# Four groups of the mix stage per interleaved expert-row dot instead of two, in a one-core hybrid decoder layer

**Trace summary.** How to read it: one execution, slowest core, us unless ns; L and a number is a source line. 1 busy time by engine, 2 the same in 40 slices (tenths; PEclk the granted TensorE clock), 3 DMA queues, 4 the chain that set the end, 5 groups by cost and what they waited for, 6 DMA issues and landing times.

```text
span 1975.2 us, 17251 instructions
## 1 busy us (share of the span) xinstructions
PE 1749.3 (89%) x6170; PEld 1115.3 (56%) x6170; DVE 1135.4 (57%) x2433; ACT 244.5 (12%) x601; POOL 697.2 (35%) x714
## 2 busy tenths in 40 slices
PE   6979899999999899999999993777999999999067
PEld 3454344343678488888888883666444444443033
DVE  0011233232120999999984558999666555567933
ACT  2002232223110102111111110000000000000023
POOL 0001233333000223343343446777645333445700
PEclk9979999999999999999999997666999999999589
DMA  6231110000544579999998998333999999999911
GB/s 200 75 117 54 32 33 22 22 11 0 178 131 152 189 262 348 370 359 380 354 374 328 409 409 345 107 107 107 383 409 409 409 409 409 409 409 408 409 48 43
DMA packets 131969, 475.53 MB, mean 241 GB/s; under 512 B 14715, under 2 KB 15739, under 8 KB 131884
## 3 DMA queue, kind: packets, MB, share of 16 engines
q0 software_dynamic: 73728, 268.47, 35.4%
q1 hardware_dynamic: 58156, 205.97, 28.1%
HBM read 471.19 MB, written 3.19 MB: 240 GB/s over the span
## 4 chain that ended last, share of the span: by engine, by line
PE 53%; DMA 27%; DVE 13%; POOL 4%; issue 2%; ACT 1%; SPq 0%; DVEq 0%; ACTq 0%; POOLq 0%
DMA arena<-in_v,eidx 20%; PE psum L1366 16%; PE psum L1215 6%; DMA arena<-in_u,eidx 6%; PE psum L1277 6%; PE psum L1113 5%; POOL arena L477 3%; PE psum L1193 3%; PE psum L1326 3%; PE psum L1237 3%; PE psum L1249 3%; PE psum L1165 2%; DVE arena L951 2%; DVE arena L1006 2%; DVE arena L1009 2%
## 5 line engine op out<-in xcount | busy, mean ns | idle before, releaser
L1366 PE MATMUL psum<-arena 128*128 128x256 f32 x2048 | 442.5, 379 | 0.7 <-ACT arena L589 0.7
L1384 PE MATMUL psum<-arena 128*128 128x512 f32 x1024 | 440.4, 593 | 2.1 <-DMA arena<-in_vd 1.4
L477 POOL DMA_INDIRECT arena<-in_u,eidx x256 | 247.2, 965 | 517.2 <-DVE dots L951 292.3
L973 DVE SCALAR_TENSOR_TENSOR arena<-arena,wts 128x1024 f32<-128x1024 f32 x254 | 325.5, 1285 | 172.7 <-DMA arena<-in_v,eidx 172.6
L1366 PEld LDWEIGHTS psum<-arena 128*128 128x128 f32 x2048 | 389.3, 190 | 53.4 <-ACT arena L589 0.9
L477 POOL DMA_INDIRECT arena<-in_v,eidx x256 | 252.7, 987 | 250.0 <-DVE arena L973 223.0
L951 DVE CUSTOM_DVE_ANT_0 arena<-psum,arena 128x1024 f32<-128x1024 f32 x256 | 304.4, 1221 | 59.8 <-DMA arena<-in_u,eidx 57.8
L1384 PEld LDWEIGHTS psum<-arena 128*128 128x128 f32 x1024 | 194.4, 190 | 246.8 <-issue 242.8
L458 POOL TENSOR_SCALAR arena<-arena 128x256 f32<-128x256 f32 (+4 forms) x128 | 105.9, 846 | 376.5 <-DVE arena L747 245.0
L1377 PE MATMUL psum<-arena 128*128 128x128 f32 x512 | 111.2, 387 | 74.6 <-POOL arena L487 29.4
L1377 PEld LDWEIGHTS psum<-arena 128*128 128x128 f32 x512 | 97.2, 284 | 88.9 <-DVE arena L1009 54.4
(11 more groups left out here) (167 smaller groups left out, 1351.2 us busy)
## 6 DMA issues: line engine op xcount, KB each, us to landing
arena<-in_ut SPq DMA_DIRECT2D x128, 512.0 KB, 6.8
arena<-in_vd SPq DMA_DIRECT2D x128, 512.0 KB, 6.8
arena<-in_wpack SPq DMA_DIRECT2D x105, 512.0 KB, 3.6
arena<-in_u,eidx POOLq DMA_INDIRECT x256, 9.2
arena<-in_v,eidx POOLq DMA_INDIRECT x256, 14.7
arena<-in_w_pg SPq DMA_DIRECT2D x8, 512.0 KB, 9.0
arena<-in_x SPq DMA_DIRECT2D x4, 512.0 KB, 4.9
arena<-bias_rows SPq DMA_DIRECT2D x8, 256.0 KB, 5.6
```

The source lines that it names most:

```text
L477: G.indirect_dma_start(out=slots[n % SLOTS], out_offset=None, in_=a["v"] if values else a["u"], in_offset=bass.IndirectOffsetOnAxis(ap=eid ...
L973: V.scalar_tensor_tensor(to, row, w, to, ALU.mult, ALU.add).then_inc(row_used, 1)
L1366: last = T.matmul(ps[6 + c % 2][:, 0:DT], u[:, k * P:(k + 1) * P], h2T1[:, k, :], start=(k == 0), stop=(k == KC - 1))
L1384: last = T.matmul(ps[BANK + 2 * t + h], mixed[:, c, t * P:(t + 1) * P], stream[:, c % SRING, h * HALF:(h + 1) * HALF], start=(c == 0), sto ...
```

**Starting point.**

- time, median of 3: 1975.43 us (1971.85 to 1976.98)
- the profiled execution: time, span: 1976.98 us, 1975.2 us
- TensorE busy, mean granted clock: 1749.3 us (89%), 0.931
- VectorE busy: 1135.4 us (57%)
- GpSimd busy: 697.2 us (35%)
- moved by DMA: 475.53 MB, mean 241 GB/s
- chain that ended last: PE 53%, DMA 27%, DVE 13%, POOL 4%

**Reference program.**

```python
v1, i1 = lax.top_k(s1, 16); v2, i2 = lax.top_k(s2, 16)       # scores against 128 keys each, 8 heads
cand = (v1[..., :, None] + v2[..., None, :]).reshape(B, S, 8, 256)
cidx = (i1[..., :, None] * 128 + i2[..., None, :]).reshape(B, S, 8, 256)
sc, pos = lax.top_k(cand, 16)
eidx = jnp.take_along_axis(cidx, pos, axis=-1)               # 128 experts of 16384 for each token
gate = jax.nn.softmax(sc, axis=-1)
act = jax.nn.gelu(jnp.einsum('td,thkd->thk', hx, u[ex]))     # one dot for each token and expert
y = jnp.einsum('thk,thkd->td', gx * act, v[ex])              # x = x + y
```

**Change tried.** The constant that sets how many groups go by for each interleaved dot, and each interleaved gather, goes from 2 to 4. The mix stage then holds 16 dots instead of 32; the dots behind it (`range(W_AT + WG // W_STEP, COLS)`) go from none to 16, and the gathers behind GpSimd's loop begin 16 rows earlier in the list.

```diff
 WGRP = 4
 WG = DT // WGRP
 W_AT = 96
-W_STEP = 2
+W_STEP = 4
 HT = 2 * P
```

**Estimate beforehand.** The prediction took the saturated gathers, ending last, as the bound: 20.5 us for 16 more rows less 13.5 us from the mix stage made 7 us slower, 1982.5 us, 8 in 10 between 1976.5 and 1988.5.

**Effect.** The changed kernel takes 1987.02 us (median of 3, 1985.88 to 1988.28) against 1975.43 us: 11.6 us slower, a ratio of the medians of 1.0059. The profiled execution took 1985.47 us, its span is 1983.6 us.

The account below looks back on a forecast made before the run.

Parts of the forecast that it names:

- What bounds the end: Behind the mix stage: the chain of waits into the tail ends on a gathered value row, not TensorE's value matmuls.
- The price of the rows: Behind the mix stage: 16 more rows at 409 GB/s cost 1.28 us apiece, 20.5 us in all.
- What the stage gives back: Mix stage: each pair of groups without its dot saves 0.7 to 1.2 us; sixteen save 11 to 19, likeliest 13.5.
- The step that failed: Mix stage: two groups with their dot take 4.94 us, 1.21 of it the dot, so without one 3.73.
- The loop through the buffers: Mix stage: one-hot, GpSimd's multiply, the group's matmuls and a handover hold a pair to about 4.25 us.
- The way to a faster time: Mix stage: whole dots freed, faster matmuls, gathers moving a little better give back 21 us or more; about 1974 us.
- the sign: Whole kernel: 7 us slower; slower by over 0.3% was given 0.58.

Follow-up runs that it names:

- the second trace of the changed kernel: The changed kernel run again with no edit, beside other runs on one chip: 1988.11 us, 12.0 us slower than the kernel before there.

**Why the prediction had the direction but not the size.**

The main cause: the change moved 16 gathered rows from a stage in which the DMA engines had time to spare (105 GB/s) into stretches where they had none (409 GB/s). There each row of 0.524 MB costs about 1.28 us, some 20 us in all, while the mix stage became only 10.6 us shorter. With the 16 rows and their dots left out and nothing else altered, the changed kernel fell by about 21 us to 1966.77 us, 9.6 us below the kernel before.

- **What bounds the end** was read rightly: the gathers and not TensorE's value matmuls. The value matmuls start 12.5 us earlier in the changed kernel and the last accumulation 8.6 us later. With the 16 rows ahead of the mix stage the value matmuls started 19 us later again, and the time stayed at 1986.80 us.
- **The price of the rows**, forecast as 20.5 us, is right: 19.7 and 21.1 us in two traces of the changed kernel. It is transfer and not VectorE's dots: without the late dots, but with their rows gathered, the stretch behind the stage took 520.3 us for 520.8, and the kernel 1985.07 us for 1988.11.
- **What the stage gives back** is the term that was mis-sized. The forecast put it at 0.7 to 1.2 us for each dot taken out and took 13.5 us in all as likeliest; 10.6 us were measured, 0.66 us a dot, just under the low end. The step that failed is that a pair of groups without a dot could take the pair's 4.94 us less the dot's whole 1.21, or 3.73 us. It can't. In the kernel before, the dots that begin at 1283.81 and 1288.80 us are 4.99 us apart, for two groups (4.94 was a count of matmul records). Four groups with one dot, where VectorE waits for nothing, take 9.09 us (1292.30 to 1301.39 in the changed kernel). So a dot taken out frees 9.98 - 9.09 = 0.89 us, sixteen 14.2 us and not 19. Waits take the rest: the changed kernel's mean from dot to dot is 9.32 us, 0.23 more, which sixteen times is 3.7 us. 14.2 - 3.7 is 10.5, close to the 10.6 measured. The next dot of the kernel before, and the timeline of the changed kernel, show it (start us, us, engine, line; in brackets idle time and releaser):

```profile
1288.80 1.21 DVE L951 CUSTOM_DVE_ANT_0 arena<-psum,arena 128x1024 f32<-128x1024 f32 x1
```

```profile
1284.83 1.42 POOL L487 TENSOR_TENSOR arena<-arena 128x512 f32<-128x512 f32 x1 [0.40 <-DVE arena L1006]
1285.26 0.68 DVE L983 TENSOR_TENSOR arena<-arena,psum 128x512 f32<-128x512 f32 x1
1285.86 0.93 DVE L1006 TENSOR_TENSOR arena<-iota,arena 128x512 f32<-128x512 f32 x1
...
1286.87 1.42 POOL L487 TENSOR_TENSOR arena<-arena 128x512 f32<-128x512 f32 x1 [0.63 <-DVE arena L1006]
...
1288.43 0.69 DVE L1006 TENSOR_TENSOR arena<-iota,arena 128x512 f32<-128x512 f32 x1 [0.44 <-PE psum L1377]
...
1291.25 1.42 POOL L487 TENSOR_TENSOR arena<-arena 128x512 f32<-128x512 f32 x1 [0.63 <-DVE arena L1006]
...
1292.30 1.21 DVE L951 CUSTOM_DVE_ANT_0 arena<-psum,arena 128x1024 f32<-128x1024 f32 x1
...
1293.44 0.68 DVE L1006 TENSOR_TENSOR arena<-iota,arena 128x512 f32<-128x512 f32 x1
...
1301.39 1.21 DVE L951 CUSTOM_DVE_ANT_0 arena<-psum,arena 128x1024 f32<-128x1024 f32 x1
```

- **Why a dot frees less than it lasts:** a one-hot that follows a dot (1293.44) finds GpSimd's multiply over and takes 0.68 us. One without a dot before it (1285.86) begins while that multiply, from 1284.83, still runs, and takes 0.93. In the kernel before, all 31 one-hots that begin during the multiply take 0.92 or 0.93 us and the other 33 take 0.68 or 0.69. So a dot hides 0.25 us of this, and the stage gets back that much less when the dot goes: the one-hot starts 1.14 us behind the dot's start, and 1.14 - 0.25 is 0.89. Two more rows point at the multiply. The extra time follows what is left of it: in the changed kernel 0.93 us with 0.38 us left, 0.79 or 0.80 with 0.25, 0.69 with 0.14 or less. And the multiply of `mixed` (L983), which reads one input from PSUM, begins during it in 62 of 64 groups of either kernel and takes 0.67 or 0.68 us there. The Trainium skill, in SBUF — State Buffer, section Who interferes with whom, says that a VectorE instruction with two SBUF inputs contends with a GpSimd instruction that reads SBUF. The one-hot has two such inputs, and these durations agree. That it is this and nothing else was not tried, since no run took GpSimd's multiply away.
- **The loop through the buffers**, which the forecast did put at up to 4.25 us a pair, is the other part: at 1288.43 the one-hot waited 0.44 us for the matmuls of the group two back. Such waits came to 9.6 us in 18 pieces, one of 3.5 us at the stage's start, against 2.4 us in one piece at its start before. A third buffer for the gated one-hot tile removed them and shortened the stage to 145.0 us, by about 3 us; the rest came back as longer one-hots, 46 of 64 now at 0.92 or more. That this gives back 13.8 us, near the forecast's 13.5, is no support for the forecast: the buffer was not part of the change.
- **The way to a faster time** that the forecast gave as strongest wanted denser groups to hold TensorE at the faster matmuls. The granted clock over the stage did rise, from 0.66 to 0.75, but the stage was bound by VectorE and its waits, and 10.6 us were far from the 21 that it needed.

The first two traces give 21.1 - 10.6 = 10.5 us, the second trace of the changed kernel 19.7 - 11.0 = 8.7 us; the medians give 11.6 and 12.0 us in two comparisons. The remaining 1 to 3 us are not explained by a stretch.

The other direction bears out the sign, and the sizes in the main. With 48 dots in the mix stage instead of the 32 of the kernel before, and 16 fewer rows ahead of it, the stage grew by 14.7 us and the kernel took 1967.05 us, 0.9947 of the time before (0.9929 to 0.9964). That is 9.3 us less, where 20.5 - 14.7 = 5.8 us would follow from the prices; the difference stays open.

**What to carry to other kernels.**

Where transfers are saturated before and behind a stage that leaves the DMA engines idle, the work to move into that stage is the transfer, and a row is worth there what it costs outside less what it costs the engine that bounds the stage: here 1.28 us against about 0.9, or 0.66 where taking the work out made the engine wait for buffers instead. To size what an interleaved instruction costs, compare the period of the loop with and without it instead of taking its duration, since it may cover a wait or a contention that comes back when it goes. An earlier start of TensorE gains nothing where a queue of gathers ends last.

**What the runs showed of the hardware that was not expected.**

An elementwise instruction of VectorE with both inputs in SBUF, the one-hot, took 0.93 us instead of 0.68 when it began with 0.38 us of GpSimd's multiply of 128x512 left, 0.79 or 0.80 with 0.25 left, and once, in the kernel with 48 dots in the stage, 1.53 with 0.98 left: each ended about 0.55 us behind the multiply. The profile shows this as busy time of VectorE and not as a wait. And fewer VectorE dots between the groups went with a higher granted clock of TensorE: 0.58 over the stage with 48 dots, 0.66 with 32, 0.75 with 16; eight group matmuls of the kernel before took 1.13 us where the granted clock read 1.00, the 2.4 GHz level (1284.30 to 1285.40 us), and 2.05 us where it read 0.50, the 1.2 GHz level (1289.30 to 1291.30 us).
